# Four merge products moved among the last PV products of a hybrid decoder block

## The edit

The first merge iteration's four products become items of kind "m" at the end of the attention stream: gate 1, gate 0, the recurrence's projection, attention's projection. The last five PV stand behind the first three of them. The stream is dealt out over 12 more slots (`T_RS - NSLOT`), with what is left put at that slot. Iterations 1 to 3 wait for their own 512 tokens of both branches and for the PSUM bank of each product; ScalarE still waits for all blocks before the first tanh. On VectorE the last mask and bias products and the last normalisation move into the items.

```diff
+    ITEMS += [(7, "m", i_) for i_ in range(4)]
...
         total = sum(item_cost(i) for i in ITEMS[NORM_END:]) + (64 - NORM_STEPS) * sum(H_COST)
+        slots += T_RS - NSLOT
...
+    M0 = {"bh": RB[("m", 2)], "ba": RB[("m", 3)], "g0": RB[("m", 1)], "g1": 3}
...
+        def merge_first(i):
+            if i == 0:
+                pe.wait_ge(S["a_tm"], 63)
+                pe.wait_ge(S["g1_in0"], 16)
+                for kt in range(8):
+                    pe.matmul(ps2(M0["g1"]), W4["g1"][0][:, kt, :], own512(kt, 0), start=(kt == 0), stop=(kt == 7))
+                return
+            bank = ring("m", i)
+            if i == 1:
+                pe.wait_ge(S["g0_in0"], 16)
...
+            elif i == 2:
+                pe.wait_ge(S["bh_in0"], 16)
+                pe.wait_ge(S["h_oh"], 58)
...
+            else:
+                pe.wait_ge(S["ba_in0"], 16)
+                for b in range(2):
+                    pe.wait_ge(S[f"a_att{b}"], 16 * 29)
...
+                mm.then_inc(S["m_mm"], 2)
...
+            elif kind == "m":
+                merge_first(x)
+                for ui in ((67, 68), (69, 70), (71,), ())[x]:
+                    pv(7, ui)
...
-        for ui in range(72 - PVLAG, 72):
-            pv(7, ui)
...
+            elif kind == "m":
+                if x == 0:
+                    mask_mul(7, 70)
+                    bias_mul(7, 70)
+                elif x == 1:
+                    bias_mul(7, 71)
+                elif x == 3:
+                    evac(63)
...
     def pe_merge(pe):
-        for b in range(2):
-            pe.wait_ge(S[f"a_att{b}"], 512)
-        pe.wait_ge(S["h_oh"], 64)
-        for it in range(32):
+        for it in range(1, 32):
...
+            if it == 1:
+                pe.wait_ge(S["h_vt"], 64)
+            elif it >= 2:
                 pe.wait_ge(S["m_mb"], it - 1)
...
+            if it < 4:
+                for b in range(2):
+                    pe.wait_ge(S[f"a_att{b}"], 16 * (29 + g))
...
+            if it == 1:
+                pe.wait_ge(S["a_tm"], 64)
+            if it < 4:
+                pe.wait_ge(S["h_oh"], 58 + 2 * g)
...
+            if it == 1:
+                pe.wait_ge(S["h_S"], 192)
...
+            if it == 1:
+                pe.wait_ge(S["h_m1"], 64)
...
     def act_merge(act):
+        for b in range(2):
+            act.wait_ge(S[f"a_att{b}"], 512)
+        act.wait_ge(S["h_oh"], 64)
```

More of the change, by code:

```diff
@@ L300, in build_program @@
     V_AFTER = {8: 15, 22: 16, 36: 17, 48: 18, 62: 19}
-    JOB_COST = {"k": 1.95, "q": 1.95, "v": 1.8, "u": C_U, "n": C_N}
+    JOB_COST = {"k": 1.95, "q": 1.95, "v": 1.8, "u": C_U, "n": C_N, "m": 1.8}
     KQ_BEFORE = [sum(1 for kind, _ in JOBS[:x] if kind != "v") for x in range(20)]
@@ L401, in build_program @@
                 users.append(("mt", 2 * h_ + MASK_TR[x_]))
+        elif kind == "m":
+            if x_ >= 1:
+                users.append(("m", x_))
         else:
@@ L411, in build_program, with merge_bank @@
         seen[RB[u_]] = u_
+    M0 = {"bh": RB[("m", 2)], "ba": RB[("m", 3)], "g0": RB[("m", 1)], "g1": 3}
+    def merge_bank(it, part):
+        if it == 0:
+            return M0[part]
+        return 4 * (it % 2) + ("bh", "ba", "g0", "g1").index(part)
     class Stream:
@@ L562, in pv @@
                 mm.then_inc(S["a_pv"], 1)
+        def merge_first(i):
[8 more added lines that the diff above has]
+                pe.wait_ge(S["g0_in0"], 16)
+                for kt in range(8):
+                    pe.matmul(ps2(bank), W4["g0"][0][:, kt, :], own512(kt, 0), start=(kt == 0), stop=(kt == 7))
+            elif i == 2:
+                pe.wait_ge(S["bh_in0"], 16)
+                pe.wait_ge(S["h_oh"], 58)
+                for kt in range(8):
+                    pe.matmul(PS[bank][:], W4["bh"][0][:, kt, :], ohgT[:, kt, 0:512], start=(kt == 0), stop=(kt == 7))
+            else:
+                pe.wait_ge(S["ba_in0"], 16)
+                for b in range(2):
+                    pe.wait_ge(S[f"a_att{b}"], 16 * 29)
+                for kt in range(8):
+                    mm = pe.matmul(PS[bank][:], W4["ba"][0][:, kt, :], attT[:, kt, 0:512], start=(kt == 0),
+                                   stop=(kt == 7))
+                mm.then_inc(S["m_mm"], 2)
         pe.wait_ge(S["const"], 5)
@@ L737, in act_attn @@
                                    func=AF.Exp).then_inc(S["a_exp"], 1)
-            else:
+            elif kind != "m":
                 bank = RB[(kind, 20 * h + x)]
@@ L955, in dve_attn @@
             yield
[L956 to L959, removed]
     def dve_step(dve, j, s_):
@@ L1228, in sp_main @@
                 continue
-            if kind == "n":
+            if kind in ("n", "m"):
                 continue
@@ L1246, in pe_merge @@
     def pe_merge(pe):
-        for b in range(2):
-            pe.wait_ge(S[f"a_att{b}"], 512)
-        pe.wait_ge(S["h_oh"], 64)
-        for it in range(32):
+        for it in range(1, 32):
             ct, g = it // 4, it % 4
-            p, b0 = ct % 2, 4 * (it % 2)
+            p = ct % 2
             cols = slice(g * 512, (g + 1) * 512)
-            if it >= 2:
+            if it == 1:
+                pe.wait_ge(S["h_vt"], 64)
+            elif it >= 2:
                 pe.wait_ge(S["m_mb"], it - 1)
             if g == 0:
+                pe.wait_ge(S[f"ba_in{p}"], 16 * (ct // 2 + 1))
+            if it < 4:
+                for b in range(2):
+                    pe.wait_ge(S[f"a_att{b}"], 16 * (29 + g))
+            for kt in range(8):
+                pe.matmul(PS[merge_bank(it, "ba")][:], W4["ba"][p][:, kt, :], attT[:, kt, cols], start=(kt == 0),
+                          stop=(kt == 7))
+            if g == 0:
                 pe.wait_ge(S[f"bh_in{p}"], 16 * (ct // 2 + 1))
+            if it == 1:
+                pe.wait_ge(S["a_tm"], 64)
+            if it < 4:
+                pe.wait_ge(S["h_oh"], 58 + 2 * g)
             for kt in range(8):
[L1259 to L1263, removed]
+                pe.matmul(PS[merge_bank(it, "bh")][:], W4["bh"][p][:, kt, :], ohgT[:, kt, cols], start=(kt == 0),
+                          stop=(kt == 7))
             if g == 0:
                 pe.wait_ge(S[f"g0_in{p}"], 16 * (ct // 2 + 1))
+            if it == 1:
+                pe.wait_ge(S["h_S"], 192)
             for kt in range(8):
-                mm = pe.matmul(ps2(b0 + 2), W4["g0"][p][:, kt, :], own512(kt, g), start=(kt == 0), stop=(kt == 7))
+                mm = pe.matmul(ps2(merge_bank(it, "g0")), W4["g0"][p][:, kt, :], own512(kt, g), start=(kt == 0),
+                               stop=(kt == 7))
             mm.then_inc(S["m_mm"], 1)
@@ L1270, in pe_merge @@
                 pe.wait_ge(S[f"g1_in{p}"], 16 * (ct // 2 + 1))
+            if it == 1:
+                pe.wait_ge(S["h_m1"], 64)
             for kt in range(8):
-                mm = pe.matmul(ps2(b0 + 3), W4["g1"][p][:, kt, :], own512(kt, g), start=(kt == 0), stop=(kt == 7))
+                mm = pe.matmul(ps2(merge_bank(it, "g1")), W4["g1"][p][:, kt, :], own512(kt, g), start=(kt == 0),
+                               stop=(kt == 7))
             mm.then_inc(S["m_mm"], 1)
     def act_merge(act):
+        for b in range(2):
+            act.wait_ge(S[f"a_att{b}"], 512)
+        act.wait_ge(S["h_oh"], 64)
         for it in range(32):
-            q, b0 = it % 2, 4 * (it % 2)
+            q = it % 2
             act.wait_ge(S["m_mm"], 2 * it + 1)
@@ L1280, in act_merge @@
                 act.wait_ge(S["m_mg"], it - 1)
-            act.activation(out=th0[q], in_=PS[b0 + 2][:], func=AF.Tanh, scale=0.5).then_inc(S["m_th"], 1)
+            act.activation(out=th0[q], in_=PS[merge_bank(it, "g0")][:], func=AF.Tanh, scale=0.5).then_inc(S["m_th"], 1)
             act.wait_ge(S["m_mm"], 2 * it + 2)
-            act.activation(out=th1[q], in_=PS[b0 + 3][:], func=AF.Tanh, scale=0.5).then_inc(S["m_th"], 1)
+            act.activation(out=th1[q], in_=PS[merge_bank(it, "g1")][:], func=AF.Tanh, scale=0.5).then_inc(S["m_th"], 1)
     def dve_merge(dve):
         for it in range(32):
-            q, b0 = it % 2, 4 * (it % 2)
+            q = it % 2
             dve.wait_ge(S["m_th"], 2 * it + 1)
-            dve.scalar_tensor_tensor(out=th0[q], in0=th0[q], scalar=1.0, in1=PS[b0][:], op0=ALU.add,
+            dve.scalar_tensor_tensor(out=th0[q], in0=th0[q], scalar=1.0, in1=PS[merge_bank(it, "bh")][:], op0=ALU.add,
                                      op1=ALU.mult).then_inc(S["m_ma"], 1)
             dve.wait_ge(S["m_th"], 2 * it + 2)
-            dve.scalar_tensor_tensor(out=th1[q], in0=th1[q], scalar=1.0, in1=PS[b0 + 1][:], op0=ALU.add,
+            dve.scalar_tensor_tensor(out=th1[q], in0=th1[q], scalar=1.0, in1=PS[merge_bank(it, "ba")][:], op0=ALU.add,
                                      op1=ALU.mult).then_inc(S["m_mb"], 1)
```

## The computation

```python
h = rmsnorm(x, attn_norm_g[l])
hq, hf, hi, hg, aq, ak, av, gl = jnp.split(h @ w_in[l], IN_SPLITS, axis=-1)
y_hg = hgrn2_mix(hq, hf, hi, hg, lb_all[l], hg_out_norm_g[l]) @ w_branch_hg[l]
...
att = moba_attention(qh, kh, vh, rel_bias_table)   # own block + top 3 past blocks
y_at = att.transpose(0, 2, 1, 3).reshape(B, S, AT_WIDTH) @ w_branch_attn[l]
gates = jax.nn.sigmoid(gl.reshape(B, S, N_BRANCH, D))
merged = gates[:, :, 0, :] * y_hg + gates[:, :, 1, :] * y_at
x = x + merged @ w_out[l]
h2 = rmsnorm(x, ffn_norm_g[l])
x = x + (jax.nn.silu(h2 @ w_ffn_gate[l]) * (h2 @ w_ffn_up[l])) @ w_ffn_down[l]
```

## Where the time went without the edit

| what | value |
|---|---|
| median of 3 runs (lowest to highest) | 1919.07 us (1916.87 to 1976.74) |
| profiled execution, its own time | 1921.37 us |
| span in the profile, slowest core | 1919.8 us (cores 1910.9 to 1919.8) |
| TensorE busy | 1764.3 us (92%) |
| VectorE, ScalarE, GpSimd busy | 1089.5, 1014.1, 441.3 us |
| mean granted TensorE clock | 0.980 |
| chain that ended last | PE 71%, DVE 9%, issue 8%, ACT 7% |

### One profiled run, no edit

The page is one execution under the profiler, slowest core; times in us unless marked ns, Lnnn a source line. Parts: engine busy times, 40 slices in busy tenths (PEclk is TensorE's granted clock), DMA queues, the critical chain, the costliest instruction groups (busy, mean ns, idle before and its releaser), DMA issues.

```text
span 1919.8 us, 44365 instructions; the slowest of 8 cores (1910.9 to 1919.8 us)
## 1 busy us (share of the span) xinstructions
PE 1764.3 (92%) x14815; PEld 1121.8 (58%) x14976; DVE 1089.5 (57%) x2412; ACT 1014.1 (53%) x1996; POOL 441.3 (23%) x662
## 2 busy tenths in 40 slices
PE   4768999989989999999899898999998999999999
PEld 3437867768678677686686773444444444444444
DVE  3677877778778687786776881221254334443111
ACT  5767878778788787787787781111143111111000
POOL 3432223223223223122222232233221111110000
PEclk9889999999999999999999998999999999999999
DMA  9553315225135034143131244233194874330332
GB/s 243 156 108 64 64 18 83 40 34 91 16 56 82 17 63 62 23 67 50 39 74 28 53 76 77 35 45 44 30 267 120 105 92 45 35 33 12 113 112 104
DMA packets 174011, 138.02 MB, mean 72 GB/s; under 512 B 105856, under 2 KB 146912, under 8 KB 173792
## 3 DMA queue, kind: packets, MB, share of 16 engines
q1 hardware_dynamic: 94320, 92.70, 20.8%
q0 software_dynamic: 79472, 42.48, 17.5%
HBM read 152.19 MB, written 17.02 MB: 88 GB/s over the span
## 4 chain that ended last, share of the span: by engine, by line
PE 71%; DVE 9%; issue 8%; ACT 7%; POOL 3%; DMA 2%; DVEq 0%; ACTq 0%; SPq 0%; POOLq 0%; another core or an unknown queue 0%
PE ps L1443 8%; PE ps L1462 8%; PE ps L1438 8%; PE ps L479 5%; PE ps L504 4%; PE ps L606 4%; PE ps L559 4%; PE ps L660 4%; PE ps L1259 3%; PE ps L1263 3%; PE ps L1272 3%; PE ps L1267 3%; PE ps L485 2%; PE ps L684 2%; PE ps L675 2%
## 5 line engine op out<-in xcount | busy, mean ns | idle before, releaser
L736 ACT ACTIVATE arena<-ps 128x512 bf16<-128x512 f32 (+1 forms) x560 | 306.4, 593 | 47.1 <-PE ps L532 41.8
L559 PE MATMUL ps<-arena 128*128 128x129 bf16 x2240 | 220.1, 222 | 17.5 <-DVE arena L896 15.0
L559 PEld LDWEIGHTS ps<-arena 128*128 128x128 bf16 x2240 | 169.5, 99 | 41.4 <-issue 26.8
L1472 ACT ACTIVATE arena<-ps 128x512 f32<-128x512 f32 x88 | 52.4, 597 | 247.7 <-PE ps L1438 247.7
L896 DVE TENSOR_TENSOR arena<-arena 128x1024 bf16<-128x1024 bf16 x216 | 164.1, 761 | 32.2 <-ACT arena L736 28.7
L528 PE MATMUL ps<-arena 128*128 128x256 bf16 x576 | 157.2, 274 | 13.8 <-ACT arena L736 7.2
L1438 PE MATMUL ps<-hT,arena 128*128 128x512 bf16 x692 | 165.9, 380 | 4.0 <-DVE ohgT L1483 3.3
L1097 POOL TENSOR_SCALAR arena<-arena 128x128 bf16<-128x128 f32 x256 | 109.9, 447 | 247.9 <-DVE arena L984 217.2
L1443 PE MATMUL ps<-hT,arena 128*128 128x512 bf16 x688 | 165.8, 381 | 0.8
L1102 POOL TENSOR_TENSOR arena<-arena 128x512 f32<-128x512 f32 x64 | 96.1, 1502 | 249.8 <-DVE arena L1003 246.9
L1479 DVE SCALAR_TENSOR_TENSOR arena<-arena,ps 128x512 f32<-128x512 f32 x88 | 60.5, 688 | 153.5 <-ACT arena L1472 153.5
(11 more groups left out here) (186 smaller groups left out, 3426.8 us busy)
## 6 DMA issues: line engine op xcount, KB each, us to landing
arena<-mask_d SPq DMA_DIRECT2D x216, 128.0 KB, 4.1
arena<-w_in POOLq DMA_DIRECT2D x72, 256.0 KB, 6.8
attT<-x_seq SPq DMA_DIRECT2D x16, 512.0 KB, 7.2
ohgT<-x_seq SPq DMA_DIRECT2D x16, 512.0 KB, 8.5
hT<-x_seq SPq DMA_DIRECT2D x16, 512.0 KB, 10.6
out<-hT SPq DMA_DIRECT2D x16, 512.0 KB, 8.7
hT<-out SPq DMA_DIRECT2D x32, 256.0 KB, 2.7
out<-hT SPq DMA_DIRECT2D x32, 256.0 KB, 2.0
```

Of the source, the lines that this page charges most:

```text
L559: mm = pe.matmul(O[:, qi * 130:qi * 130 + 129], P[:, c:c + 128], Vaug[:, 2 * n + r_, 0:129], start=(n == 0 and r_ == 0 and qi == 0), stop= ...
L736: act.activation(out=PT[u % 6][:, 0:w], in_=PS[RB[("u", u)]][:, 0:w], func=AF.Exp).then_inc(S["a_exp"], 1)
```

## Measured

About level: a run takes 0.28% less time than it did.

The changed kernel took 1915.89 us (median; 1911.11 lowest) against 1921.13 us for the kernel before (1916.77 lowest), 15 executions each: ratio 0.9972, 95% interval [0.9962, 0.9981]. It is faster by 5.4 us (0.0028 x 1921); 10 us had been forecast. In the profiled execution the span of the slowest core is 1910.3 us, and over the eight cores it averages 1903.7 us (before: 1919.8 and 1914.5).

A forecast was written before the change was run, and what follows sets the result against it. TensorE was taken as bound by waits before the merge; without a hole group 2 begins 13 us earlier, 3 us is allowed for remaining holes, and TensorE-bound later stages keep about 10 us: 1909 us, range 1902 to 1917.

The forecast's parts named there:

- what waits: Before the third merge group: the chain from last PV through transpose takes about 5 us, laxer than 8.6 us of products.
- the 1165.3 us worked out for no hole: Start of merge group 2: 6.5 us old work plus 13.8 us for two groups from 1145, 13 us earlier.
- the 3 us allowed for what stays: Before the merge: holes that stay, as recurrence hops remain serial and 1.73 us products stand before some of them.
- the sum has 6.5: TensorE from 1145 us: about 6.5 us of old work left, the part at half clock counted at full.
- where the products stand: Before the merge: group 0's four products of 1.73 us move into the hole, some before recurrence hops.
- the step from the handover to the time: Stages behind the merge: bound by TensorE (19.9 of 20 us busy), they keep the gain of about 10 us.
- the strongest way to the other side: Pacing through all eight heads: 0.015 us lost per slot, 18 us over 1200 slots, would give 1927 us.

## Review

### Why the prediction was right in its mechanism and too large in its size

**The main cause.** The kernel is faster because TensorE's hole before the merge, an idle stretch with half clock behind it, is nearly closed. With every attention unit in its place and only the handover put back (first iteration's products, waits and last PV as in the kernel before), a core took 1911.2 us on the mean, the kernel before 1910.8 and the changed kernel 1902.4, all on one chip: the handover is worth 8.8 us per core. Putting it back raised idle time plus time lost to half clock at the hole from 3.7 us to 11.5 us. In their profiles 7.1 of the 8.8 us are there when the merge ends (1379.1 against 1372.0 us); most of the rest is half clock that fewer cores meet on the way to the first FFN product (0.4 us per core instead of 1.7). In the profiled executions of the kernels before and after, the hole shrank from 10.6 us of idle time to 4.0, the granted clock between 1150 and 1165 us rose from 0.50 to 0.77 (1.2 GHz most of the time) to 1.00 (2.4 GHz), and the first product no longer takes 3.19 us instead of 1.73. In the kernel before the clock fell within the 5 us from 1150 in which TensorE was busy for 1.28, and rose while the merge's products ran without a gap. On the cause of such a fall, the Trainium skill, "TensorE: Matmul & The Clock Gate", Part 1, says: "the default state is throttled, and activity releases the throttle". The trace agrees.

**Right: what waits.** The prediction held that the last transpose would no longer stand before the third merge group, and it does not. On the slowest core that group began at 1168.18 us, against the 1165.3 us worked out for no hole and 1168 with the 3 us allowed for what stays. So close an agreement is in part luck. The rows give 5.8 us of old work from 1145 us, counted at full clock, where the sum has 6.5. And the two profiles show different cores: core 0 of the kernel before reached its last weight load for the recurrence's first product at 1135.5 us, core 3 of the changed kernel at 1132.7, so 2.8 of the 10.3 us between their third groups were there ahead of the handover. What stays of the hole is 2.0 us for the state copies of the recurrence on GpSimd, 0.6 and 0.4 us of VectorE's steps, and 0.9 us for a gate weight load that nobody had reckoned with.

**Right in part: where the products stand.** With the four products at slots 1269 to 1278, ahead of the recurrence's last steps, and no more slots, a core took as long as in the kernel before (1911.4 us both, on one chip). Only a part of that is the hole, which cost 6.5 us there, 3.7 in the changed kernel and 14.2 in the kernel before. The rest was lost in the heads ahead of it, where the shorter table packs the units closer: 4.1 us more idle time and half clock than in the kernel before (in one profile each) and 3.1 us more of TensorE's other time.

**Wrong: the step from the handover to the time.** The size of the hole was right: by idle time and half clock its cost fell from 14.2 us to 3.7, by 10.5. What failed is the step that carried 10 us to the end of the kernel undiminished, since the later stages are bound by TensorE. Two terms were left out or sized wrongly, and of the 6.9 us between the forecast and the measured time another 2.1 lie in the starting point: the forecast stands on 1919.07 us for the kernel before, and the measured pair has 1921.13.

- The new dealing table (how many items of the stream are done at each slot). It was taken as neutral in the likeliest case, and as a loss of 18 us in the strongest way to the other side. It differs from the old one at 989 of the first 1280 slots. With the old table up to the last recurrence group and the new handover behind it, a core took 1900.7 us, 10.1 below the kernel before: just the forecast gain. The changed kernel's table gave 1.7 of that back (95% interval 0.6 to 3.0). The price is there by the third merge group: on cores with complete records, TensorE's time up to it, less idle time and half clock, is 1018.6 us under the new table, 1017.1 under the old one with the new handover, and 1016.4 in the kernel before.
- The slowest core. The time is that of the slowest of eight. On the chip where both were run again, cores gained 8.4 us on the mean and the slowest 7.6; in the measured pair of the change itself the slowest gained 5.4 us. Those last 2.2 us stay unexplained: on the second chip the time of the kernel before rests on three executions, and no run tells a difference of chips from chance. The slowest core stands 6 to 7 us above the mean core in the changed kernel (1912.2 against 1904.8; 1908.5 against 1902.4), and 5 us in the kernel before (1916.3 against 1911.4). In the profile of the changed kernel the cores part behind the merge: the way from the last merge product to the first FFN product takes 63.6 us on core 0 and 68.3 us on core 3. TensorE's waits there, core 0 and then core 3 (L1499 is the FFN's first product, L1390 the transposes of the output projection):

```profile
PE ps L1499 <- DVE ohgT L1544: 3.3, 1, 3.3
PE ps L1390 <- DVE hT L1435: 2.1, 1, 2.1
...
PE ps L1390 <- DVE hT L1435: 4.7, 4, 2.1
PE ps L1499 <- DVE ohgT L1544: 3.3, 1, 3.3
```

The 2.6 us more on core 3 come from late residual tiles: VectorE waits 23.1 us for them there and 14.4 us on core 0. Most of the remaining 2 us is clock: time lost to half clock in that stage is 1.7 us on core 3 and none on core 0. The mean clock is the third number from the right in these windows of the cores 0, 1, 3 and 7:

```profile
1370.00:1460.00 90.00, 84.58 (x479) 41.72 (x478) 48.62 (x60) 36.71 (x55) 22.83 (x43) 0.98 0.85 222
...
1370.00:1460.00 90.00, 81.92 (x470) 39.91 (x469) 45.99 (x57) 35.99 (x53) 22.21 (x42) 1.00 0.82 216
...
1370.00:1460.00 90.00, 81.99 (x453) 39.54 (x452) 44.66 (x55) 35.98 (x53) 22.22 (x42) 0.95 0.82 216
...
1370.00:1460.00 90.00, 84.58 (x487) 42.01 (x485) 48.96 (x61) 36.67 (x55) 22.79 (x43) 1.00 0.87 222
```

Late residual tiles are not the main reason, though: with 13 of the 16 left out of both kernels the slowest core gained 6.1 us and the mean core 8.2, a gap no smaller than with them (7.6 and 8.4). Why the cores spread more in the changed kernel, and how much of the loss falls to clock stretches that some cores escape and others meet, stays open.

**A pair of profiles hid the loss.** Between the two profiled executions the spans of the cores fell by 10.8 us on the mean (1914.5 to 1903.7) and the slowest by 9.5, as if the forecast had held. But that execution of the kernel before was a long one: its merge ended at 1382.2 us, where another profile of the same code up to there ended it at 1378.6, and its cores average 1911.4 and 1910.8 us over many executions on the two chips of the experiments.

**Not foreseen: another way to the same gain.** With the attention units alone spread over twelve more slots, and every merge product left in the merge, the kernel took 1909.0 us against 1917.8 before, on one chip (8.0 us less by the mean core). Its hole was still 7.8 us long on core 3. Idle time and half clock cost 4.2 us less in the hole (10.0 against 14.2), where the units run on to slot 1292, beside the recurrence's last steps; where the other 4 us come from stays open. In the changed kernel the units end at slot 1286 and the products follow: both fill one hole. Their gains do not add, as the changed kernel gained 8.4 us by the mean core, on the other chip.

### What to carry to other kernels

A hole between two stages is worth its idle time and the half clock behind it, and it closes best where the moved work stands among the serial hops (3.7 us of it left here), not ahead of them (6.5 left). When one schedule table deals out a whole kernel, changing its length or its contents to serve the end moves everything before it, and that can give or take as much as the end does: test the table and the end apart. On eight cores, forecast the slowest core from several executions; the gain shown by one pair of profiles was 4 us too large here.

### What the runs showed of the hardware

Five weight loads of 256 KB that GpSimd issued within 3 us (1141.75 to 1144.67 us, core 3) landed late: the last took 10.5 us, where the page of the profile gives 5.5 us as the median of its kind. The last was the only one that a product waited for: 0.9 us on this core, 1.8 us on core 6. The four issued ahead of it hold weights of the second column tile, which is needed only after the four groups of the first; that an earlier issue of the last would save this wait was not run.

The same waits brought a fall of the clock on one core and not on another. In the windows from 1130 to 1170 us, which hold the long hole, the kernel before shows a mean clock of 0.83 on all eight cores. Behind the merge it is otherwise: from 1370 to 1460 us TensorE waited 2.1 us and 3.3 us for VectorE both on core 4 of the kernel before and on core 7 of the changed one, and the mean clock there was 0.97 on the first and 1.00 on the second.
